# A two-layer diffusion step on one core: who multiplies the low parts of the gates

### Which function is being tuned?

```python
def peer(h, wq, keys, u, v):                       # t tokens, 8 heads
    q = (x @ wq).reshape(t, PEER_HEADS, 2, PEER_HALF)
    sc = jnp.einsum('thpc,hpnc->thpn', q, keys)    # 2 x 128 key scores per head
    s_top, i_top = lax.top_k(sc, PEER_TOPK)        # 16 best of each half
    cand = s_top[:, :, 0, :, None] + s_top[:, :, 1, None, :]
    cs, ci = lax.top_k(cand, PEER_TOPK)            # 16 best pairs
    idx = i1 * PEER_N_KEYS + i2                    # expert numbers, i1 and i2 taken from i_top by ci
    g = jax.nn.softmax(cs, axis=-1)
    act = jax.nn.gelu(jnp.einsum('thkd,td->thk', u[idx], x)) * g
    return jnp.einsum('thk,thkd->td', act, v[idx])
```

### What was edited?

`ACT_RESTS` goes from 4 to 6, so ScalarE makes the low parts of six tokens of a slot. Pool makes the last two in one operation, queued right behind its high part of the same slot. VectorE's low part is gone, with the two operations per tile that prepared its operand (`pair`, `lowp`). TensorE waits for `rest_pool` instead of `rest_dve`.

```diff
-ACT_RESTS = 4
+ACT_RESTS = 6
...
                     pool.tensor_tensor(
                         parts[:, G % SLOTS, 0, :, :], hot[:, G % SLOTS, :, 0, :],
                         high[:, t % 2, t0:t0 + HOT].unsqueeze(2).to_broadcast([P, HOT, P]), ALU.mult).then_inc(high_ready, 1)
+                    pool.tensor_tensor(
+                        parts[:, G % SLOTS, 1, ACT_RESTS:HOT, :], hot[:, G % SLOTS, ACT_RESTS:HOT, 0, :],
+                        low[:, t % 2, t0 + ACT_RESTS:t0 + HOT].unsqueeze(2).to_broadcast([P, HOT - ACT_RESTS, P]), ALU.mult
+                    ).then_inc(rest_pool, 1)
...
-                            if unit % 2 and n == 6:
-                                gate_pairs()
...
-                            if r == 1 and 1 <= i <= PER_UNIT:
-                                low_part(PER_UNIT * (unit - FIRST_HOT) + i - 1)
...
-                    v.wait_ge(pickT_ready, t + 1 + L * DT)
-                    sums.append(mark(v.tensor_copy(pair[:, :, :], low[:, t % 2, :].unsqueeze(2).to_broadcast([P, P, 2]))))
...
-                    v.tensor_tensor(
-                        twos(parts[:, G % SLOTS, 1, ACT_RESTS:HOT, :]), twos(hot[:, G % SLOTS, ACT_RESTS:HOT, 0, :]),
-                        lowp.bitcast(F16).rearrange("p (t two) -> p t two", two=2)[:, n + ACT_RESTS:n + HOT, :].unsqueeze(2)
-                        .to_broadcast([P, HOT - ACT_RESTS, P // 2, 2]), ALU.mult).then_inc(rest_dve, 1)
...
-                pe.wait_ge(rest_dve, G + 1)
+                pe.wait_ge(rest_pool, G + 1)
```

More of the change, by code:

```diff
@@ L372, in build @@
                 low4 = sb("low4", [P, HALF * TOPK], U16, where=rt)
-                pair = sb("pair", [P, P, 2], F16, where=rt)
                 i12 = sb("i12", [P, 2, 2, PH * TOPK], where=rt)
@@ L397, in build @@
         zeros = bankD[0][:, 896:896 + HALF * TOPK]
-        lowp = bankD[0][:, 768:768 + P]
         num16 = actg[:, :].bitcast(F16).rearrange("p (t j two) -> p t j two", j=2, two=2)
@@ L482, in build @@
         rest_act = sem("rest_act")
-        rest_dve = sem("rest_dve")
+        rest_pool = sem("rest_pool")
         g_full = sem("g_full")
```

### Where does the old version spend its time?

The page is one execution under the profiler, slowest core; times in us unless marked ns, Lnnn a source line. Parts: engine busy times, 40 slices in busy tenths (PEclk is TensorE's granted clock), DMA queues, the critical chain, the costliest instruction groups (busy, mean ns, idle before and its releaser), DMA issues.

```text
span 3145.0 us, 48632 instructions
## 1 busy us (share of the span) xinstructions
PE 2996.8 (95%) x15946; PEld 2500.2 (79%) x15946; DVE 2781.8 (88%) x5570; ACT 1209.7 (38%) x2077; POOL 1912.8 (61%) x1387
## 2 busy tenths in 40 slices
PE   7998988889999999999999898799999999999998
PEld 6856655578999999999998455489999999999997
DVE  3464598979999999999998699989999999999998
ACT  3332356633333333333333347633333333333333
POOL 1000166667777887776674058777777877777773
PEclk8999999999999999999999999999999999999999
DMA  5231466899999999999999456899999999999995
GB/s 230 75 133 52 143 233 272 332 373 407 408 405 407 401 403 387 410 410 403 396 403 349 147 170 255 320 350 407 410 409 409 399 400 389 410 393 409 409 408 217
DMA packets 253595, 1049.34 MB, mean 334 GB/s; under 512 B 23600, under 2 KB 73520, under 8 KB 206384
## 3 DMA queue, kind: packets, MB, share of 16 engines
q0 software_dynamic: 147456, 536.94, 43.2%
q1 hardware_dynamic: 104304, 460.72, 38.1%
q10 hardware_dynamic: 1728, 50.33, 3.8%
HBM read 994.68 MB, written 53.22 MB: 333 GB/s over the span
## 4 chain that ended last, share of the span: by engine, by line
PE 77%; DVE 15%; DMA 4%; issue 2%; ACT 1%; POOL 1%; SPq 0%; DVEq 0%; POOLq 0%; ACTq 0%
PE bankA L1746 10%; PE bankA L1744 10%; PE bankA L1745 10%; PE bankD L1757 7%; PE bankD L1758 7%; PE bankD L1756 7%; PE bankA L1702 4%; PE bankA L1758 4%; PE bankA L1757 4%; PE bankA L1756 3%; DVE hot L1446 3%; DMA wch<-in_wq 2%; DMA hT<-in_u,idxc 1%; PE bankD L1945 1%; PE bankD L1959 1%
## 5 line engine op out<-in xcount | busy, mean ns | idle before, releaser
L1744 PE MATMUL bankA<-hh,uh 128*128 128x384 f32 x2048 | 687.3, 336 | 1.0 <-DVE ul L1498 1.0
L1746 PE MATMUL bankA<-hh,ul 128*128 128x384 f32 x2048 | 687.5, 336 | 0.0
L1745 PE MATMUL bankA<-hl,uh 128*128 128x384 f32 x2048 | 686.0, 335 | 0.0
L735 POOL DMA_INDIRECT hT<-in_v,idxc x320 | 455.8, 1424 | 180.1 <-issue 66.5
L735 POOL DMA_INDIRECT hT<-in_u,idxc x320 | 451.5, 1411 | 172.1 <-issue 73.2
L883 ACT ACTIVATE wt<-bankA 128x384 f32<-128x384 f32 x256 | 125.9, 492 | 1033.0 <-PE bankA L1746 1033.0
L1514 DVE SCALAR_TENSOR_TENSOR wch<-hT,a,wch 128x1024 f32<-128x1024 f32 x320 | 399.1, 1277 | 9.6 <-DMA hT<-in_v,idxc 9.5
L1757 PE MATMUL bankD<-vl,wh 128*128 128x512 f32 x1024 | 399.9, 390 | 0.0
L1758 PE MATMUL bankD<-vh,wl 128*128 128x512 f32 x1024 | 399.4, 390 | 0.0
L1756 PE MATMUL bankD<-vh,wh 128*128 128x512 f32 x1024 | 398.4, 389 | 0.0
L1505 DVE CUSTOM_DVE_ANT_0 hT<-hT,htok 128x1024 f32<-128x1024 f32 x320 | 382.5, 1219 | 17.1 <-DMA hT<-in_u,idxc 15.9
(11 more groups left out here) (256 smaller groups left out, 5588.3 us busy)
## 6 DMA issues: line engine op xcount, KB each, us to landing
uraw<-in_uT SPq DMA_DIRECT2D x128, 1024.0 KB, 9.9
vraw<-in_vP SPq DMA_DIRECT2D x128, 1024.0 KB, 7.9
wch<-in_wq SPq DMA_DIRECT2D x68, 1024.0 KB, 5.5
gates_scratch<-gbuf ACTq DMA_DIRECT2D x12, 4096.0 KB, 16.5
wch<-gates_scratch SPq DMA_DIRECT2D x64, 768.0 KB, 16.4
wch<-in_ada SPq DMA_DIRECT2D x19, 2048.0 KB, 8.8
wch<-in_qkv SPq DMA_DIRECT2D x3, 2048.0 KB, 24.1
adap<-in_ada SPq DMA_DIRECT2D x3, 2048.0 KB, 13.1
```

What stands on the lines that cost most here:

```text
L735: pool.indirect_dma_start(out=row_buf[slot], out_offset=None, in_=table.rearrange("l e d -> (l e) d"), in_offset=bass.IndirectOffsetOnAxis ...
L1744: pe.matmul(abank[c], hi, hh[:, k, :], start=k == 0, stop=False)
L1745: pe.matmul(abank[c], hi, hl[:, k, :], start=False, stop=False)
L1746: last = pe.matmul(abank[c], lo, hh[:, k, :], start=False, stop=k == K - 1)
```

### What were the times without the change?

| | |
|---|---|
| median of three runs | 3145.86 us |
| the profiled execution: its own time | 3147.45 us |
| its span, first to last instruction | 3145.0 us |
| mean granted TensorE clock | 0.981 |
| busy, of the span: PE, DVE, ACT, POOL | 95%, 88%, 38%, 61% |
| gate table of layer 0, first to last one-hot of 48 | 418.2 to 607.0 us |
| gate table of layer 1, first to last one-hot of 48 | about 1857 to 2019.7 us |

### Did it help?

The edit hardly moved the run time (+0.29%).

The changed kernel takes 3155.53 us (median of 10 runs, 3149.15 to 3163.66), the kernel before 3146.22 (10 runs, 3143.86 to 3150.60). The ratio is 1.0029, 95% interval 1.0021 to 1.0037: 9 us slower, 6.6 to 11.6. The forecast, 3162.5, was on the right side and 7 us too high. The profiled execution of the changed kernel took 3159.14 us, with a span of 3157.3 us, 12.3 us longer than that of before.

The account below looks back on a forecast made before the run. The bound was to move from VectorE to Pool at the same pace, with VectorE's comparison held: layer 1 +12 and layer 0 +4.8, 16.8 us on the profiled 3147.45, is 3164.3, given as 3162.5 for the median; range 3146 to 3174.

Parts of the forecast that it names:

- The bound moves to Pool: Layer 1's gate units: Pool needs 29.0 and 27.8 us, where VectorE took 28.93 and 27.82; same pace.
- The comparison waits for the last high part: End of a unit: VectorE's mask comparison is held until Pool's last high part ends, 1.8 us more per unit.
- It runs ahead by three slots at most and then waits for TensorE to free one: Layer 1's gate units: VectorE's 25.5 us a unit buy nothing, as it waits for slots.
- third rival: More VectorE operations, candidate additions included, are stopped: 1.85 us in each of 6 + 2 full units, +15, 3177; chance 0.13.
- ScalarE fits: Gate units of layer 1: two more low parts a slot add 4.8 us a unit, bringing ScalarE to 26.0.
- Layer 1, +12: Layer 1's gate stretch: units 11 us longer in all, and the store and what waits for it about 12 us later.
- Layer 0, +4.8: Layer 0's gate stretch: +1.8 in unit 3, +0.6 and twice +0.2 in between, about 2 at the end.
- This goes on to the last gates, as I know of no slack there: Layer 0's end: the last adaLN loads are released about 2 us later, and that delay reaches the last gates.
- The sum: Whole kernel: 12 + 4.8 = 16.8 us on the profiled 3147.45, 3164.3; given as 3162.5 for the median.
- No blocking: First rival: VectorE's comparisons slip between Pool's operations, so Pool's pace alone counts; +4, 3150; chance 0.26.
- A cheaper operation: Second rival: Pool's new operation costs under 0.58 us and comparisons slip; at 0.46, 3143, or 3133; chance 0.14.

Follow-up runs that it names:

- run 4: Kernel before, with Pool repeating the high part of each slot's last two tokens and TensorE waiting for it: 3163.60 us, ratio 1.0052.
- run 5: Changed kernel without Pool's new operation (TensorE reads the first two tokens' low parts instead of the last two's): 3147.22 us, ratio 1.0000.
- run 6: Run 2 with Pool's new operation left out as well: 3137.64 us, ratio 0.9972 to the kernel before.
- Run 2: Run 1, with the constant of the first mask comparison in PSUM as well: 3156.83 us, ratio 1.0032 to the kernel before.
- run 1: Changed kernel, with the second factor of the candidate additions copied to PSUM: 3159.07 us, ratio 1.0039 to the kernel before.
- run 7: Kernel before, with six low parts on ScalarE, two on VectorE, and the additions' second factor copied to PSUM: 3142.34 us, ratio 0.9988.
- run 3: Kernel before, with six low parts on ScalarE and the last two on VectorE, Pool as before: 3153.39 us, ratio 1.0018.

### Why was the prediction right, and where it was not?

**The bound moves to Pool: right.** The new operation was put at 0.58 us and goes by at 0.57 to 0.58 a slot. Pool's list was put at 27.8 us for the shorter kind of unit; from 1884.77 to 1912.74 it took 27.97, 0.17 of it waiting for the first one-hot. For the longer kind it was put at 29.0 with 1.2 of waiting, and took 28.97 with 1.16. Runs 4, 5 and 6 show that this list, and not ScalarE or VectorE, makes the units long.

The Trainium skill (GPSIMD Engine Reference, section Elementwise) has about 2.6 cycles an element for an operation with two inputs; at the 1.2 GHz that the page gives, 256 elements take 0.55 us and 1024 take 2.2, an estimate without any fixed part. The trace says 0.61 and 1.89 us: an element costs 1.67 ns between the two sizes, less than the 2.17 of that estimate. The page's case is 32-bit and this one 16-bit; no run here shows whether that is why.

**The comparison waits for the last high part: right, one hold short.** The step put it at the end of that high part, with 0.35 us for a stop of Pool and 0.3 for a low part slipping in. Pool was not stopped (its high parts run 1.88 to 1.91 us), the operation ahead of the comparison took the wait for the high part, and the comparison was held a second time, by the low part. Run 2 prices that at 0.47 us. The sum was 29.55 and 30.75, measured 29.66 and 30.66, with one unit of the shorter kind at 30.28, whose comparison came only behind Pool's list. That it fits to 0.1 us is luck: in the shown unit the high part ended at 27.40 us (forecast 27.55 with the stop), and the mask came 2.26 us later (forecast 2.0).

**"It runs ahead by three slots at most and then waits for TensorE to free one": wrong as a description of the changed kernel.** VectorE waited 0.9 us for gates there. The third rival's event, held additions, took place, at 4.0 us a unit, and used up the same time. The rival had priced it as an addition to the forecast; run 1 shows that it cost nothing there, as VectorE's wait for Pool lay under it.

**ScalarE fits: right.** Runs 6 and 7 run six low parts a slot in units as short as 25.3 and 26.9 us; at seven its list is full.

**Layer 1, +12: 10.8.** Units +11.35 (forecast 11), the part behind them −0.5 (forecast +1).

**Layer 0, +4.8: this step failed.** "This goes on to the last gates, as I know of no slack there": there is slack, in TensorE's waits for loads. First the kernel before: TensorE's waits for query weights in layer 0's gate stretch (us in total, times, longest), its wait for an adaLN chunk ahead of the last gates, and the store of the last gates.

```profile
PE bankA L1702 <- DMA wch<-in_wq: 12.9, 4, 4.5
...
612.02 2.60 PE L1719 MATMUL bankA<-wch,cs 128*32 128x512 f32 x16 [4.07 <-DMA wch<-in_ada]
...
620.60 0.34 ACTq L828 DMA_DIRECT2D gates_scratch<-gbuf  x1
```

Then the changed kernel: the same waits, the load of unit 4 that its chain of work goes through, and the store.

```profile
PE bankA L1678 <- DMA wch<-in_wq: 3.7, 3, 2.1
...
454.45 15.86 DMA wch<-in_wq
...
616.95 0.34 ACTq L830 DMA_DIRECT2D gates_scratch<-gbuf  x1
```

Before, TensorE stood still for 17.0 us for loads, 4.1 of them ahead of the last gates; in the changed kernel for 3.7 us, and not at the end. The longer work seems to have gone into these waits. The load of unit 4 was issued at 454.45, 2.0 us later than before, and still the units after it started at 479.63 and 513.42, for 479.23 and 513.86 before. The six units together grew by 2.0 us, and yet the last store left 3.7 us earlier. The other runs fit: where Pool has its longer list (the change, runs 1, 2 and 4) TensorE waits 0 to 4.5 us for loads in this stretch, in all others 13 to 22. This is read off the traces; no run changed the loads. With this term at nothing the forecast would have been 3157.7.

**The sum.** Its terms, 16.8 us on the median of 3145.86, make 3162.7, and 3162.5 is given. In the two profiled executions, the 4.1 us by which the untouched stretches differ hide more than half of layer 0's miss; that is luck.

**The rivals.** No blocking (+4, 3150) is refuted by the held operations at the units' ends: L1374 at all six, the comparison at five. A cheaper operation is refuted by its 0.61 us, with 0.57 to 0.58 to the next start.

### What carries over to other kernels?

An engine that reads 99% busy may be standing still inside its instructions: compare the durations of the same line before and after, as the waits don't list such holds. When work moves to Pool, count Pool's whole list for the unit and look at what VectorE does beside it; a hold costs nothing while VectorE would wait for that list anyhow, and everything once it wouldn't. Before a delay is carried on to the end of a stage, add up what the engines of that stage wait for otherwise; the delay may go into those waits. One operand in PSUM took the additions and the comparison out of the conflict, and then even a small shift of work was worth its count (run 7).

### What had not been expected of the hardware

A shift of a few tenths of a us decided who stops whom: in the kernel before VectorE's additions stopped Pool (0.49 us for a pair of high parts), and in run 3, arriving 0.67 us before a high part's end, they were held for 2.3 us more.

A VectorE operation with one SBUF tensor as input was held as well: the 16-bit scalar operation on 128x64 (L1374 of the changed kernel) took 0.18 us beside an idle Pool, 0.45 in the row above and 1.43 in run 2. The kernel before, all 20 of its kind, in ns:

```profile
L1376 DVE TENSOR_SCALAR pick<-ci x20: 180/180/182, 376.8 to 2039.2; 128x64 uint16<-128x64 uint16 x20
```

The Trainium skill (SBUF — State Buffer, section Who interferes with whom) names such scalar operations among those that can take the port pair shared with Pool for a whole instruction; the trace agrees. The maxima and index searches on SBUF tensors kept their durations beside the same high parts (a search took 278 to 279 ns on average before, 284 to 287 ns in the changed kernel).
